# One mask product for all heads of a piece, and compressed attention units on 128 rows

## The diff under test

In the row-maximum pass the masks are no longer added head by head. The heads' key products come first, and then each mask is added to all heads of the piece in one product, whose moving side repeats the mask over the heads. A piece with one head keeps its one product for each mask. The columns are the same in number. Of the products with tri 128 become 74 (pieces of 128, 256 and 640 keys and the like have several heads in their last piece), of those with cmask 64 become 16, and the 32 with wstart stay, each in a piece of one head.

Compressed units work on 128 rows: the keys and values are padded from 63 to 128 rows, and the compressed mask is one table of 184 columns, read at an offset that shifts by 8 columns for each block of queries, in place of 8 tables of 64 columns. The tiles of compressed keys are larger and lie elsewhere in SBUF, and VectorE writes the pads of group 0 a few instructions later.

```diff
+PER_TILE = P // CMP_STRIDE
+CMASK = (TT - 1) * PER_TILE + P
...
-        cmask = small("cmask", [P, TT, CW], BF16)
+        cmask = small("cmask", [P, CMASK], BF16)
...
-        kcAB = [place(f"kcAB{g}", at, [P, 2, CW], F32R) for g, at in enumerate((140, 196.25))]
+        kcAB = [place(f"kcAB{g}", at, [P, 2, P], F32R) for g, at in enumerate((195.25, 198))]
...
+        def cmp_mask(i, keys):
+            at = (TT - 1 - i) * PER_TILE
+            return cmask[:, at:at + keys]
...
-                    nc.scalar.activation(pT[0:nr, u % RING, :], bank[0:nr, 3 + at % 2, :], ACT.Exp).then_inc(exp_done, 1)
+                    nc.scalar.activation(pT[:, u % RING, :], bank[:, 3 + at % 2, :], ACT.Exp).then_inc(exp_done, 1)
...
-                    masks.append((0, CW, cmask[:, i, :]))
+                    masks.append((0, CW, cmp_mask(i, CW)))
...
+                o = bank[:, b, 0:heads * w].rearrange("p (r n) -> p r n", r=heads)
+                kh = kcAB[g][:, 0, 0:CW] if kind == "cmp" else kAB[g][:, 2 * (kind == "win"), k0 + c:k0 + c + w]
                 for r in range(heads):
-                    o = bank[:, b, r * w:(r + 1) * w]
-                    kh = kcAB[g][:, 0, :] if kind == "cmp" else kAB[g][:, 2 * (kind == "win"), k0 + c:k0 + c + w]
-                    ins = nc.tensor.matmul(o, q_tile(g, i)[:, r0 + r, :], kh, start=True, stop=not masks)
-                    for m, (a, mw, mask) in enumerate(masks):
-                        ins = nc.tensor.matmul(o[:, a:a + mw], identb[:, :], mask, start=False, stop=m == len(masks) - 1)
+                    ins = nc.tensor.matmul(o[:, r, :], q_tile(g, i)[:, r0 + r, :], kh, start=r == 0,
+                                           stop=not masks and r == heads - 1)
+                for m, (a, mw, mask) in enumerate(masks):
+                    ins = nc.tensor.matmul(o[:, :, a:a + mw], identb[:, :],
+                                           mask.unsqueeze(1).broadcast_to([P, heads, mw]), start=False,
+                                           stop=m == len(masks) - 1)
...
-                    nr, kh, kl, mask = CW, kcAB[g][:, 0, :], kcAB[g][:, 1, :], cmask[:, i, :]
+                    kh, kl, mask = kcAB[g][:, 0, :], kcAB[g][:, 1, :], cmp_mask(i, P)
...
-                o = bank[0:nr, 3 + turn % 2, :]
+                o = bank[:, 3 + turn % 2, :]
...
-                    nc.tensor.matmul(o, ones[:, 0:nr], shift[:, n % SHIFTS, :, :], start=False,
+                    nc.tensor.matmul(o, ones[:, :], shift[:, n % SHIFTS, :, :], start=False,
...
-                nc.tensor.matmul(o, vh, pT_h[0:nr, u % RING, :], start=j == 0, stop=False)
-                nc.tensor.matmul(o, vh, pT_l[0:nr, u % RING, :], start=False, stop=False)
-                nc.tensor.matmul(o, vl, pT_h[0:nr, u % RING, :], start=False, stop=j == blocks - 1).then_inc(pv_done, 1)
+                nc.tensor.matmul(o, vh, pT_h[:, u % RING, :], start=j == 0, stop=False)
+                nc.tensor.matmul(o, vh, pT_l[:, u % RING, :], start=False, stop=False)
+                nc.tensor.matmul(o, vl, pT_h[:, u % RING, :], start=False, stop=j == blocks - 1).then_inc(pv_done, 1)
```

More of the change, by code:

```diff
@@ L447, in build @@
         wtmp = small("wtmp", [P, REP])
-        kcAB = [place(f"kcAB{g}", at, [P, 2, CW], F32R) for g, at in enumerate((140, 196.25))]
+        kcAB = [place(f"kcAB{g}", at, [P, 2, P], F32R) for g, at in enumerate((195.25, 198))]
         va = place("va", 202.25, [P, 4, TT], F32)
-        vc_h = [place(f"vc_h{g}", at, [CW, HD + 1], F32R) for g, at in enumerate((144.75, 196.75))]
-        vc_l = [place(f"vc_l{g}", at, [CW, HD + 1], F32R) for g, at in enumerate((145.03125, 197.03125))]
+        vc_h = [place(f"vc_h{g}", at, [P, HD + 1], F32R) for g, at in enumerate((144.75, 196.75))]
+        vc_l = [place(f"vc_l{g}", at, [P, HD + 1], F32R) for g, at in enumerate((145.03125, 197.03125))]
         w2 = place("w2", 145.375, [HD, 2, HD], F32)
@@ L1063, in _ @@
             nc.gpsimd.memset(wstart[:, :], 0.0).then_inc(consts_made, 1)
-            nc.gpsimd.memset(cmask[:, :, :], 0.0).then_inc(consts_made, 1)
+            nc.gpsimd.memset(cmask[:, :], 0.0).then_inc(consts_made, 1)
             nc.gpsimd.memset(any31[:, :], 1.0).then_inc(consts_made, 1)
@@ L1073, in _ @@
                                     base=0, pattern=[[1, P]], channel_multiplier=-1).then_inc(consts_made, 1)
-            nc.gpsimd.affine_select(out=cmask[:, :, :], in_=cmask[:, :, :], compare_op=ALU.is_ge, fill=NEG,
-                                    base=1 - CMP_BLOCK, pattern=[[P, TT], [-CMP_STRIDE, CW]],
+            nc.gpsimd.affine_select(out=cmask[:, :], in_=cmask[:, :], compare_op=ALU.is_ge, fill=NEG,
+                                    base=1 - CMP_BLOCK + (TT - 1) * P, pattern=[[-CMP_STRIDE, CMASK]],
                                     channel_multiplier=1).then_inc(consts_made, 1)
@@ L1388, in _ @@
                     u, n, j = slot["unit"]
-                    nr = CW if tasks[n][1] == "cmp" else P
                     at = unit_at[u]
@@ L1393, in _ @@
                     after(act, ptl_done, 0, u - RING + 1)
-                    nc.scalar.activation(pT[0:nr, u % RING, :], bank[0:nr, 3 + at % 2, :], ACT.Exp).then_inc(exp_done, 1)
+                    nc.scalar.activation(pT[:, u % RING, :], bank[:, 3 + at % 2, :], ACT.Exp).then_inc(exp_done, 1)
                     act.wait_ge(exp_done, at + 1)
                     after(act, pv_done, 0, u - RING + 1)
-                    nc.scalar.activation(pT_h[0:nr, u % RING, :], pT[0:nr, u % RING, :], ACT.Copy).then_inc(pth_done, 1)
+                    nc.scalar.activation(pT_h[:, u % RING, :], pT[:, u % RING, :], ACT.Copy).then_inc(pth_done, 1)
                 if slot["heads"] is not None:
@@ L1760, in pad_compressed @@
             def pad_compressed(g, zero):
-                ch.link(nc.vector.tensor_scalar(vc_h[g][:, 0:HD], zero[0:CW, 0:HD], 0.0, None, ALU.mult))
-                ch.link(nc.vector.tensor_scalar(vc_l[g][:, :], zero[0:CW, 0:HD + 1], 0.0, None, ALU.mult))
-                ch.link(nc.vector.tensor_scalar(vc_h[g][:, HD:HD + 1], zero[0:CW, 0:1], 0.0, 1.0, ALU.mult, ALU.add))
+                ch.link(nc.vector.tensor_scalar(vc_h[g][:, 0:HD], zero[:, 0:HD], 0.0, None, ALU.mult))
+                ch.link(nc.vector.tensor_scalar(vc_l[g][:, :], zero[:, 0:HD + 1], 0.0, None, ALU.mult))
+                ch.link(nc.vector.tensor_scalar(vc_h[g][:, HD:HD + 1], zero[:, 0:1], 0.0, 1.0, ALU.mult, ALU.add))
             def value_ones(g, zero):
@@ L1932, in compressed_pads @@
             def compressed_pads(g):
-                nc.vector.tensor_scalar(kcAB[g][:, :, NCMP:CW], ident[:, 0:2].unsqueeze(2), 0.0, None, ALU.mult)
+                nc.vector.tensor_scalar(kcAB[g][:, :, NCMP:P], ident[:, 0:2].unsqueeze(2).broadcast_to([P, 2, P - NCMP]), 0.0,
+                                        None, ALU.mult)
             def compressed_values(g, step):
@@ L1970, in _ @@
             nc.vector.tensor_scalar(ones[:, :], ident[:, :], 0.0, 1.0, ALU.mult, ALU.add)
-            compressed_pads(0)
             compressed_values(0, 2)
@@ L1974, in _ @@
             evacuate_keys(LAST - 1)
+            compressed_pads(0)
             def low_part(u, n, j):
                 dve.wait_ge(pth_done, u + 1)
-                nr = CW if tasks[n][1] == "cmp" else P
-                nc.vector.tensor_tensor(pT_l[0:nr, u % RING, :], pT[0:nr, u % RING, :],
-                                        pT_h[0:nr, u % RING, :].bitcast(F32), ALU.subtract).then_inc(ptl_done, 1)
+                nc.vector.tensor_tensor(pT_l[:, u % RING, :], pT[:, u % RING, :],
+                                        pT_h[:, u % RING, :].bitcast(F32), ALU.subtract).then_inc(ptl_done, 1)
             def pair_low_part(n):
@@ L2653, in scores @@
                 if kind == "cmp":
-                    nr, kh, kl, mask = CW, kcAB[g][:, 0, :], kcAB[g][:, 1, :], cmask[:, i, :]
+                    kh, kl, mask = kcAB[g][:, 0, :], kcAB[g][:, 1, :], cmp_mask(i, P)
                 else:
-                    nr, at = P, k0 + j * P
+                    at = k0 + j * P
                     kh, kl = (kAB[g][:, 2 * (kind == "win") + a, at:at + P] for a in range(2))
@@ L2687, in values @@
                 if kind == "cmp":
-                    nr, vh, vl = CW, vc_h[g][:, :], vc_l[g][:, :]
+                    vh, vl = vc_h[g][:, :], vc_l[g][:, :]
                 else:
                     ty = 0 if kind == "slc" else 1
-                    nr, vh, vl = P, v_h[g][:, ty, k0 // P + j, :], v_l[g][:, ty, k0 // P + j, :]
+                    vh, vl = v_h[g][:, ty, k0 // P + j, :], v_l[g][:, ty, k0 // P + j, :]
                 o = bank[0:HD + 1, 5 + n % 2, :]
-                nc.tensor.matmul(o, vh, pT_h[0:nr, u % RING, :], start=j == 0, stop=False)
-                nc.tensor.matmul(o, vh, pT_l[0:nr, u % RING, :], start=False, stop=False)
-                nc.tensor.matmul(o, vl, pT_h[0:nr, u % RING, :], start=False, stop=j == blocks - 1).then_inc(pv_done, 1)
```

(3 more changed lines are left out.)

## What the kernel has to compute

```python
def block(i):
    sc = einsum('bqgrd,bngd->bqgrn', qb, kc) * scale           # compressed: 63 keys
    cval = c_end[None, :] <= t[:, None]
    pc = softmax(where(cval, sc, NEG)) * any(cval)
    o_c = einsum('bqgrn,bngd->bqgrd', pc, vc)
    ...
    ss_ = einsum('bqgrd,bqgkd->bqgrk', qb, ksel) * scale        # selected
    ps = softmax(where(kpos <= t, ss_, NEG))
    ...
    sw = einsum('bqgrd,bkgd->bqgrk', qb, kwb) * scale           # window of 512
    pw = softmax(where(wmask, sw, NEG))
```

## The kernel as it stood

| | |
|---|---|
| median of 3 executions | 2003.41 us (2000.82 to 2005.33) |
| span of the profiled execution | 2004.2 us |
| TensorE busy (PE) | 1948.5 us, 97%, 9289 products |
| VectorE busy (DVE) | 1215.9 us, 61% |
| ScalarE busy (ACT) | 840.9 us, 42% |
| chain that ended last | PE 72%, DVE 3%, issue 1%, ACT 1%, POOL 1% |
| row-maximum mask products (L2590) | tri 128 times, cmask 64 times, wstart 32 times; first at 159.2 us, last at 491.3 us |
| compressed unit's products on 64 rows | 16 of each form |

### Its profile

The page is one execution under the profiler, slowest core; times in us unless marked ns, Lnnn a source line. Parts: engine busy times, 40 slices in busy tenths (PEclk is TensorE's granted clock), DMA queues, the critical chain, the costliest instruction groups (busy, mean ns, idle before and its releaser), DMA issues.

```text
span 2004.2 us, 25100 instructions
## 1 busy us (share of the span) xinstructions
PE 1948.5 (97%) x9289; PEld 1575.9 (79%) x9289; DVE 1215.9 (61%) x1993; ACT 840.9 (42%) x1452; POOL 466.6 (23%) x358
## 2 busy tenths in 40 slices
PE   7998899998999999999999999999999999999999
PEld 6897566555878888888887888887788888888887
DVE  6857776876653455334536543547766666667964
ACT  4535587876433333331123132224443444344442
POOL 2001124422142233210000000002354354434620
PEclk9999999999999999999999999999999999999999
DMA  6300000000233323326311313502232332347342
GB/s 170 61 1 1 1 1 1 1 20 24 73 98 114 95 63 88 123 95 210 105 48 53 110 43 105 189 1 74 84 121 93 102 121 90 105 165 281 106 134 92
DMA packets 175333, 173.49 MB, mean 87 GB/s; under 512 B 25755, under 2 KB 135533, under 8 KB 175213
## 3 DMA queue, kind: packets, MB, share of 16 engines
q1 hardware_dynamic: 173645, 171.51, 27.7%
q10 hardware_dynamic: 1568, 0.39, 0.1%
HBM read 130.72 MB, written 41.16 MB: 86 GB/s over the span
## 4 chain that ended last, share of the span: by engine, by line
PE 72%; DVE 3%; issue 1%; ACT 1%; POOL 1%; DVEq 0%; ACTq 0%; POOLq 0%
PE bank L2700 12%; PE bank L2702 12%; PE bank L2701 12%; PE bank L2842 5%; PE bank L2844 5%; PE bank L2843 5%; PE bank L2965 4%; PE bank L3026 3%; PE bank L3024 3%; PE bank L3022 3%; PE bank L2918 1%; PE bank L2917 1%; PE bank L2919 1%; DVE t_f L2051 0%; DVE t_l L2056 0%
## 5 line engine op out<-in xcount | busy, mean ns | idle before, releaser
L2700 PE MATMUL bank<-t_h,block_h 128*128 128x512 f32 x320 | 124.8, 390 | 1.8 <-DVE bank L2109 1.8
L2702 PE MATMUL bank<-t_h,block_l 128*128 128x512 f32 x320 | 124.5, 389 | 0.0
L2701 PE MATMUL bank<-t_l,block_h 128*128 128x512 f32 x320 | 124.5, 389 | 0.0
L1984 DVE TENSOR_TENSOR block_l<-raw,block_h 128x512 fp32r<-128x512 f32 x68 | 67.2, 991 | 91.8 <-ACT block_h L1345 91.8
L2700 PE MATMUL bank<-actT_h,block_h 128*128 128x512 f32 x304 | 119.6, 393 | 3.3 <-DVE actT_l L2401 3.0
L3022 PE MATMUL bank<-right_h,left_h 128*128 128x512 f32 x308 | 119.8, 389 | 0.0
L3024 PE MATMUL bank<-right_l,left_h 128*128 128x512 f32 x308 | 119.8, 389 | 0.0
L3026 PE MATMUL bank<-right_h,left_l 128*128 128x512 f32 x308 | 119.8, 389 | 0.0
L2702 PE MATMUL bank<-actT_h,block_l 128*128 128x512 f32 x304 | 118.9, 391 | 0.0
L2701 PE MATMUL bank<-actT_l,block_h 128*128 128x512 f32 x304 | 118.9, 391 | 0.0
L1394 ACT ACTIVATE pT<-bank 128x512 f32<-128x512 f32 (+1 forms) x148 | 87.8, 593 | 72.3 <-PE bank L2672 60.8
(11 more groups left out here) (416 smaller groups left out, 5335.9 us busy)
## 6 DMA issues: line engine op xcount, KB each, us to landing
raw<-in_w_in SPq DMA_DIRECT2D x60, 512.0 KB, 4.7
raw<-in_w_up SPq DMA_DIRECT2D x44, 512.0 KB, 5.2
left_raw<-spilled SPq DMA_DIRECT2D x77, 256.0 KB, 2.7
gates_kept<-kept SPq DMA_DIRECT2D x28, 512.0 KB, 2.6
spilled<-spill_s SPq DMA_DIRECT2D x44, 256.0 KB, 2.0
sig_all<-gates_kept SPq DMA_DIRECT2D x20, 512.0 KB, 3.4
raw<-in_w_branch SPq DMA_DIRECT2D x16, 512.0 KB, 3.5
block<-in_w_down SPq DMA_DIRECT2D x6, 1024.0 KB, 7.2
```

The source lines that it names most:

```text
L1984: nc.vector.tensor_tensor(operand_l(n), pair_source(n), operand_h(n).bitcast(F32), ALU.subtract).then_inc(pair_low, 1)
L2700: nc.tensor.matmul(out, wh, b[0][:, kt, :], start=start and kt == 0, stop=False, skip_group_check=seeded)
L2701: nc.tensor.matmul(out, wh, b[1][:, kt, :], start=False, stop=False, skip_group_check=seeded)
L2702: ins = nc.tensor.matmul(out, wl, b[0][:, kt, :], start=False, stop=stop and kt == 3, skip_group_check=seeded)
```

## On the chip

Run time went down by 0.52%.

The changed kernel took 1993.23 us (median of 5 executions, 1991.41 to 1993.36) against 2003.03 us for the kernel before beside it: a ratio of 0.9948, 95% interval 0.9937 to 0.9958, so 9.8 us less. Measured again beside the experiments it took 1996.57 us (8 executions, 1992.33 to 1998.58) against 2002.31 us (25 executions, 1996.99 to 2006.01): a ratio of 0.9968, interval 0.9956 to 0.9981, 5.7 us less. It is faster both times; the size carries an uncertainty that the experiments had to deal with.

What follows compares the result with a forecast made beforehand. TensorE was taken as the nearest limit in attention. Compressed units (4.3 us) and merged masks (some 2 us) made 6 us in sum, about 4 counted after waits, giving 1999.2 us, range 1994.0 to 2003.5 us.

Steps and rivals of the forecast that it cites:

- TensorE is the nearest limit in attention: Attention stage: TensorE busy 47.71 of 50 us at full clock, against VectorE 39.02 and ScalarE 38.29.
- its savings mostly shorten the span: Attention stage: TensorE time taken out should mostly shorten the span, and later stages only start earlier.
- 4 of 6 us: Whole change: of 6 us saved in sum, about 4 count, because some turns into waits.
- waits for VectorE's maxima and ScalarE's exponentials: Attention: some of the 6 us saved turns into these waits, as both engines are not far behind; about 4 us count.
- a compressed unit at 0.27 us saved: Four score products of a compressed unit: 1.20 us on 64 rows, 0.93 on 128; times 16 units, 4.3 us.
- the merge at 2 us together: Row-maximum pass: about 1 us over 16 compressed pieces, as much again from 54 tri products that go.
- the loads of the queries set the pace of a pair: Compressed piece: weight loads seem to set 0.16 us a pair; four heads' weights must still be loaded, so 0.5 to 0.65 us after.
- a compressed piece of 0.63 us as the usual one: Row-maximum pass: a compressed piece of eight short products takes 0.63 us before the merge, 0.5 to 0.65 us after.
- the way to a slower kernel: Merged product last in its bank delays VectorE's reductions, 0.1 us at 50 pieces; near 2008 us; chance 0.07 slower by over 0.2%.
- ScalarE and VectorE were said to pay nothing for 128 rows: Compressed units: wider rows add nothing, instructions keep 512 elements per partition; the late pads are one small instruction.

## Review

### Why the prediction was right in direction and too small

The cause of the faster time is TensorE's pace inside attention: at equal columns, the same products follow one another more closely. Each of the 16 compressed units (a block of compressed keys by 512 columns) is shorter by some 0.4 us in its score and value products once it works on 128 rows, and each of the 42 pieces of the row-maximum pass in which a mask is merged is shorter by 0.10 to 0.12 us. From the first compressed unit to the last transposes of attention the kernel went from 303.3 to 295.9 us in two profiles of the changed kernel that agree within 0.1 us. That stage alone accounts for 7.4 us. The merge of the masks alone took 3.3 us from it, the 128 rows alone 5.6 us (up to 1.7 us of that by less time at low clock), and by whole times each gained 0.18% alone (0.08 to 0.28%).

- The prediction said that TensorE is the nearest limit in attention and that its savings mostly shorten the span. That held: about 11.4 us of its time went and 7.4 us reached the end of the stage. The prediction counted 4 of 6 us. Its share came out right partly by luck: it put the loss down to waits for VectorE's maxima and ScalarE's exponentials, and it was waits for the gated outputs that grew (below).
- It priced a compressed unit at 0.27 us saved, by its four score products. They gave 0.20 us (1.20 to 1.00 us). The step that failed is that the unit was costed by its scores alone: its three value products, on 64 rows before, had also lost time where TensorE went from full rows to 64 and back, 0.33, 0.28 and 0.32 us in place of 0.24, 0.23 and 0.23. That is 0.23 us more, or 0.43 us for a whole unit and some 6.9 us for 16, against 4.3 forecast. The first edge is a late load: on 64 rows the weights of the first value product were loaded only 0.32 us behind the start of the product ahead, on 128 rows, in 14 of 16 units, together with it. With only these value products put back on 64 rows, each of the 16 units showed the late load and the old pace again, and the stage took 1.4 us longer. The trace of before showed this loss already, but three units later than the scores, where it was not looked for.
- It priced the merge at 2 us together, on the argument that the loads of the queries set the pace of a pair. That step was mis-sized too. The merge gave 4.7 us of pace, 4.5 of it inside the stage: 0.12 us in each of 26 pieces with a triangular mask (3.1 us, forecast 1) and 0.10 in each of 16 compressed ones (1.6 us, forecast 1). The prediction had also read a compressed piece of 0.63 us as the usual one, where the median piece took 0.55. A pair of float32r key product and bfloat16 mask took 0.19 us; four key products in a row take 0.12 us each. Alternating between the two kinds is part of the price: with the old number of mask products, but all behind the key products, a four-head piece took 1.01 us, between 1.06 alternating and 0.94 merged. Whether the type of the weights or the order of the writes makes it so was not tested.
- It named, as the way to a slower kernel, waits for the maxima because the merged product comes last in its bank, 0.1 us at each of 50 merged pieces (the change merges 42). These waits stayed at 3.7 and 3.8 us. What grew were the waits for the gated outputs of GpSimd (7.2 to 8.8 us) and of VectorE (0 to 1.8 us).
- ScalarE and VectorE were said to pay nothing for 128 rows. That held for each instruction: the exponential of 512 columns took 0.59 us on 64 rows and 0.60 on 128, its high part 0.63 on both, VectorE's low part 0.68 on both (medians). Busy in all were ScalarE for 840.9 us before and 840.2 after, VectorE for 1215.9 and 1220.2.
- The measured 9.8 us is more than the 7.4 us of the stage. The same kernel, measured again, gained 5.7 us, and two profiles of it differ by 5.7 us outside the stage and by 0.05 us in it. Spells of low clock make much of such differences. Behind the stage each one more, of 3.4 us, made the rest of the kernel some 1.7 us longer in seven profiles of six kernels, and nothing else there differed by more than 0.1 us. Ahead of it, the kernel with the merge alone, on the old tables, reached the first compressed unit at 210.29 us, and the changed kernel at 210.00 and 212.45 us. Where the spells fall was not controlled, so whether anything of the 2.4 us beyond the stage would last stays open; the second time speaks against it.

Two rules bear on the edges. The Trainium skill, "TensorEngine Tiling (Array Packing)", section Key Properties, states that changing the tiling mode, and not just the tile, drains TensorE. The traces agree in form, a loss of 0.08 to 0.09 us at each change from full rows to 64 and back, with the second and third value product 0.23 to 0.24 us apart in between; that the array changed its mode there was not shown. The Trainium skill, "TensorE: Matmul & The Clock Gate", section "LDWEIGHTS (loading the stationary operand)", states that the time of a load goes with the columns and not with the rows. The traces agree there too: on 128 rows a load of 65 columns took 0.14 us and one of 128 columns 0.19 us, and a load of 128 columns on 96 rows 0.19 us as well, all of float32r; the load of 65 columns on 64 rows took 0.13 us. So a shorter tile of values had next to nothing to win on the load.

### What to carry to other kernels

Where TensorE is the limit, read the distances of starts and not the durations, and compare a product with an equal one in other company: in these traces a tile on 64 rows, and an alternation of float32r and bfloat16 products, cost their neighbours time, and padding to the shape of the neighbours can be cheaper than the smaller shape. Follow a change of shape through every product that reads the tile, also those that come some units later. When a gain is under half a per cent, compare a stretch that begins and ends at the same instructions in several profiles; here it repeated within 0.1 us, in two profiles with the same low-clock time in it at nearly the same places, while whole times of one kernel spread over up to 9 us. Look at where the low-clock spells lie before a difference of 1 or 2 us is read.

### What the runs showed of the hardware

- Three value products on 64 rows between products on 96 to 128 rows: 1.17 us from the product ahead to the one behind; on 128 rows 0.92 us, at the same 512 columns. On 64 rows the first one's weights were loaded 0.32 us behind the start of the product ahead, on 128 rows together with it.
- Four bfloat16 products of 128 columns, each with its own load of the same 128x128 identity, went at 0.05 us each when in a row, but a pair of float32r and bfloat16 took 0.19 us in alternation. A load of 128x128 weights took 0.10 us in bfloat16 and 0.19 us in float32r.
- The granted clock fell to its lower level for a few microseconds at a time, up to about 10, often within or just behind a wait of TensorE of 1.5 us or more (in the kernel before, at 187.65 us within the wait that ended at 188.22 us, and at 566.53 us behind a wait of 2.98 us that ended at 565.55 us). After the same idle time it did not always fall: TensorE waited 2.98 us at the same place in the first profile of the changed kernel, and no low clock followed there. A spell of 3.4 us behind attention made the kernel some 1.7 us longer.
